# Where TensorE waits for bank 0 in the feed-forward step of a two-layer encoder trunk

## The chip, the cores and the metric

The kernel runs on one core of one Trainium2 chip. Its five engines (TensorE for matmuls, VectorE, ScalarE, GpSimd and SyncE) each work through an instruction queue of their own and wait for one another through semaphores. The metric is the device time of one execution in microseconds (us), as the median of several runs. In the profile PE is TensorE, PEld its weight loads, DVE VectorE, ACT ScalarE, POOL GpSimd and SP SyncE.

## The reference

The input x is 256 rows (positions) of 1024 values, float32. Two layers are computed; each has a half-step feed-forward, an attention block with two kinds of heads, and a second half-step feed-forward, each followed by a layer norm.

```python
D_MODEL = 1024; SEQ = 256; DEPTH = 2; D_FF = 2816; FFN_RESIDUAL = 0.5

def swiglu(x, w_gate, w_up, w_down):
    return (jax.nn.silu(x @ w_gate) * (x @ w_up)) @ w_down

for l in range(DEPTH):
    x = layer_norm(ALPHA * x + FFN_RESIDUAL * swiglu(x, ffn1_w_gate[l], ffn1_w_up[l], ffn1_w_down[l]), ...)
    h = x @ w_in[l]
    ...
    x = layer_norm(ALPHA * x + mixed @ w_out[l], ...)
    x = layer_norm(ALPHA * x + FFN_RESIDUAL * swiglu(x, ffn2_w_gate[l], ffn2_w_up[l], ffn2_w_down[l]), ...)
```

Here `mixed` is the output of eight stick-breaking heads and eight chunked softmax heads, each head normalised. The change lies in the feed-forward alone.

## The kernel before

**Precision.** Every float32 factor is split into a high part in a type that TensorE takes at full rate and a low part, the rest. A product is three matmuls: high by high, low by high and high by low. ScalarE makes the high parts (`w_hi`, `h_hi`) by copies, VectorE the low parts (`w_lo`, `h_lo`) by subtractions, and SyncE loads the weights in units of 128 x 2048 values into `raw`.

**One feed-forward.** There are four of them (function `ffn(l, f, count)`, layers l = 0, 1 and f = 0, 1). The 2816 hidden values are worked on in 11 groups of 256, one group a step. A step j has, for 256 hidden values: the gate `x @ w_gate`, the up product `x @ w_up`, `h = silu(gate) * up`, and the down product of the h of an earlier group. The down products of nine groups are done in a Winograd-like form of seven products (numbered 1 to 7, `product(m)`), each of three 512-column matmuls into an own PSUM bank (1 to 7) that accumulates over the steps.

**What sets the order.** The order on TensorE is written out by hand. Gate and up of step j from 2 on are computed in halves of 128 hidden values (`gate_half`, `up_half`, each 16 matmuls made by `wide_half`, eight of 512 columns and eight of 256), and all four halves of a step are written into the same PSUM bank, bank 0. So each half has to wait until ScalarE has copied the half before it out of the bank:

- `copy_gate(j, c)`, line 626, copies gate half c into `gate_sums` (a part of `soft_t`) and counts up `gate_copied`, two per step;
- `copy_up(j, c)`, line 638, copies up half c into `ez` and counts up `up_copied`.

Between the halves stand the products of the down side, which don't touch bank 0. A step runs on TensorE as: gate half 0; parts of products 6 and 4; gate half 1; products 2 and 1 (six matmuls); up half 0; product 3 and two matmuls of 5; up half 1; the last of 5, product 7 and the first of 6. The second half of that list, from products 2 and 1 on, is the function `step`. Its start waits for `hlo_done` (the low half of h, VectorE line 1133) and for `lo_part` (low weights of products 1 to 3). The wait for `gate_copied` stands in `up_half`, ahead of up half 0.

Steps 2 to 7 are a loop on TensorE (`pe.Fori(2, SF - 1)`, SF = 9), step 8 is written out behind it. Step 1 stands ahead of the loop: its bank 0 holds the gate of the next group, computed in one piece by `gate(1)`, and is emptied by a SiLU on ScalarE (line 570, `silu_done`); there `up_half(1, 0, first=True)` waits for `silu_done`.

In the profile all matmuls of `wide_half` and `product` have line 1568, that of the helper `plain`; `columns` has lines 1424 to 1426.

Of the kernel before, what the change touches and what calls it, by code (L numbers as in the profile page):

```python
# [126 lines left out]
def trunk(nc, x_in, first_in, stream, ln_gb, mix_g, rel_band, out):  # L127
    ctx = ExitStack()
    with ctx:
# [6 lines left out]
        def sem(name):  # L136
            return ctx.enter_context(nc.semaphore(name))
# [92 lines left out]
        silu_done = sem("silu_done")  # L230
# [15 lines left out]
        gate_copied = sem("gate_copied")  # L246
# [58 lines left out]
        def split(l, rel):  # L305

            return l * UNITS + (rel + 4)
# [4 lines left out]
        def it(l, f, j):  # L312

            return l * (2 * FP) + (f * FP) + j

        def seven_step(l, f, j):

            return (2 * l + f) * SF + j

        def wide_gate(l, f, j):  # L320

            return (2 * l + f) * (SF - 2) + (j - 2)

        def wide(l, f, j):

            return (2 * l + f) * SF + (j - 1)
# [1094 lines left out]
        def _(pe):  # L1421
# [153 lines left out]
            def ffn(l, f, count):  # L1575
                base = FFN_BASE[f]

                def gate(j):
                    pe.wait_ge(silu_done, it(l, f, j) + 1)
                    pe.wait_ge(up_copied, 2 * wide(l, f, j) + 2)  # L1580
                    columns(l, base + 3 * j + 2, 2, bank[0])

                def wide_half(slot, c):
                    for kc in range(KC):
                        w = at(slot, slice(kc * 256 + c * P, kc * 256 + (c + 1) * P))
                        if kc % 2 == 0:
                            plain(bank[0][:, :], w_hi[:, w], xT[:, :, kc, :], start=kc == 0)
                            last = plain(bank[0][:, 0:T], w_lo[:, w], xT_hi[:, kc, :])
                        else:
                            plain(bank[0][:, 0:T], w_lo[:, w], xT_hi[:, kc, :])  # L1590
                            last = plain(bank[0][:, :], w_hi[:, w], xT[:, :, kc, :], stop=kc == KC - 1)
                    return last

                def gate_half(j, c):

                    if c == 0:
                        pe.wait_ge(lo_ready, split(l, base + 3 * j + 2))
                        pe.wait_ge(up_copied, 2 * wide(l, f, j) + 2)
                    else:
                        pe.wait_ge(gate_copied, 2 * wide_gate(l, f, j) + 1)  # L1600
                    wide_half(2, c).then_inc(unit_used if c else gate_first, 1)

                def up_half(j, c, first=False):

                    if c == 0:
                        if first:
                            pe.wait_ge(silu_done, it(l, f, j) + 2)
                        else:
                            pe.wait_ge(gate_copied, 2 * wide_gate(l, f, j) + 2)
                        pe.wait_ge(up_lo_first, (2 * l + f) * (SF - 1) + j)  # L1610
                    else:
                        pe.wait_ge(lo_ready, split(l, base + 3 * j + 3))
                        pe.wait_ge(up_copied, 2 * wide(l, f, j + 1) + 1)
                    wide_half(0, c).then_inc(unit_used if c else up_first, 1)

                def product(m, start=False, signal=None, parts=(0, 1, 2)):

                    a, b = WINOGRAD[m]
                    w = at(1, seven(b))
                    h = (h_hi[:, a, :], h_hi[:, a, :], h_lo[:, a, :])  # L1620
                    d = (w_hi[:, w], w_lo[:, w], w_hi[:, w])
                    for i in parts:
                        last = plain(M[m][:, :], h[i], d[i], start=start and i == 0,
                                     stop=signal is m_done and i == 2)
                    if signal is not None:
                        last.then_inc(signal, 1)

                def rest(stop=False):

                    product(6, signal=m_done if stop else None, parts=(1, 2))  # L1630
                    product(4, signal=unit_used)

                def step(j, stop=False, first=False):
                    n = seven_step(l, f, j)
                    finished = m_done if stop else None
                    pe.wait_ge(hlo_done, it(l, f, j) + 1)
                    pe.wait_ge(lo_part, 2 * n + 1)
                    product(2)
                    product(1, signal=finished)
                    up_half(j, 0, first)  # L1640
                    product(3, signal=None if stop else pure_used)
                    pe.wait_ge(lo_part, 2 * n + 2)
                    product(5, parts=(0, 1))
                    up_half(j, 1)
                    product(5, signal=finished, parts=(2,))
                    product(7, signal=m_done if stop else parts_used)
                    pe.wait_ge(lo_ready, split(l, base + 3 * j + 4))
                    product(6, parts=(0,))

                def step_with_gate(j, stop=False):  # L1650
                    gate_half(j, 0)
                    rest()
                    gate_half(j, 1)
                    step(j, stop)

                if count == 0:
# [17 lines left out]
                for i, m in enumerate(order):  # L1674
# [7 lines left out]
                        pe.wait_ge(hf_done, it(l, f, 1) + 1)  # L1682
                    product(m, True, {3: pure_used, 7: parts_used, order[6]: unit_used}.get(m))
                gate(1)
                step(1, first=True)
                with pe.Fori(2, SF - 1) as j:
                    step_with_gate(j)
                step_with_gate(SF - 1, stop=True)
                rest(stop=True)

# [191 lines left out]
            for l in range(DEPTH):  # L1882
                ffn(l, 0, phase(l, 0))
                attention(l)
                ffn(l, 1, phase(l, 2))
# [69 lines left out]
```

## Time and profile before

| what | us |
|---|---|
| median of 3 runs | 962.36 (962.33 to 965.61) |
| the profiled execution, its own time | 965.61 |
| its span in the profile | 963.9 |
| TensorE busy | 951.2 (99%) |
| VectorE busy | 846.6 (88%) |
| ScalarE busy | 631.7 (66%) |
| GpSimd busy | 21.0 (2%) |
| TensorE's granted clock, mean | 0.996 of full |

The span is the time from the first to the last recorded instruction; the rest of the execution's time lies around it. Busy times of TensorE are modelled at the end of each matmul, since matmuls are pipelined: a row that says 0.39 us can be followed 0.23 us later by the next. For TensorE the distance from start to start is therefore the measure. In a timeline the bracket at the end of a row names the idle time ahead of the instruction and what ended it.

### The profile page before, as it was taken

How to read it: one execution, taken by the hardware profiler on the slowest of the kernel's cores; microseconds unless marked ns; L12 is line 12 of the kernel's file. 1: busy time of each engine (PE TensorE's matmuls, PEld its weight loads, DVE VectorE, ACT ScalarE, POOL GpSimd, SP SyncE). 2: the span in 40 equal slices, each digit the busy share in tenths (PEclk: the TensorE clock that was granted, in tenths of full speed). 3: DMA queues.
4: the chain of work that ended last, by engine and by line, in shares of the span. 5: the costliest groups of instructions: out<-in, count | busy, mean ns of one | idle time of the engine just before them, and what ended most of it. 6: DMA issues, size and time to landing. Idle time of an engine off the chain costs nothing.

```text
span 963.9 us, 15664 instructions
## 1 busy us (share of the span) xinstructions
PE 951.2 (99%) x5610; PEld 829.0 (86%) x5610; DVE 846.6 (88%) x1097; ACT 631.7 (66%) x759; POOL 21.0 (2%) x53
## 2 busy tenths in 40 slices
PE   9999999999999999999999999999999999999996
PEld 9978888899788988888998888898997889888885
DVE  6999998965798999998989999988558989999986
ACT  6556666557885667676566666655678756767653
POOL 0000000001000000000000000000010000000000
PEclk9999999999999999999999999999999999999999
DMA  8575744663335555555636575544633446555554
GB/s 317 206 260 204 276 176 175 218 242 108 132 115 191 208 192 219 176 220 203 224 98 224 203 274 205 212 158 198 219 133 101 172 164 217 219 179 215 178 186 156
DMA packets 34655, 187.31 MB, mean 194 GB/s; under 512 B 3888, under 2 KB 3888, under 8 KB 19504
## 3 DMA queue, kind: packets, MB, share of 16 engines
q1 hardware_dynamic: 33120, 177.22, 51.6%
q0 software_dynamic: 1488, 9.45, 2.5%
q8 instruction: 31, 0.51, 0.2%
q14 instruction: 16, 0.13, 0.0%
HBM read 185.61 MB, written 1.05 MB: 194 GB/s over the span
## 4 chain that ended last, share of the span: by engine, by line
PE 88%; DVE 8%; DMA 2%; issue 1%; ACT 1%; DVEq 0%; SPq 0%; ACTq 0%
PE bank L1568 58%; PE bank L1424 10%; PE bank L1426 9%; PE bank L1425 9%; DMA raw<-stream 1%; DVE w_lo L940 1%; PE bank L1487 1%; DVE w_lo L897 1%; DVE xn L993 1%; DVE stick_t L919 1%; DVE w_lo L906 1%; PE bank L1798 1%; DVE xn L1012 1%; DVE w_lo L959 0%; DVE qT L1027 0%
## 5 line engine op out<-in xcount | busy, mean ns | idle before, releaser
L1568 PE MATMUL bank<-xT,w_hi 128*128 128x512 f32 (+1 forms) x1056 | 335.1, 386 | 0.9 <-ACT w_hi L882 0.8
L1568 PEld LDWEIGHTS bank<-xT,w_lo 128*128 128x128 f32 x1008 | 187.7, 189 | 41.6
L497 ACT ACTIVATE w_hi<-raw 128x2048 fp32r<-128x2048 f32 x116 | 221.6, 1910 | 1.4 <-DMA raw<-stream 1.0
L1568 PE MATMUL bank<-xT,w_lo 128*128 128x256 f32 x1008 | 197.3, 279 | 0.0
L1568 PEld LDWEIGHTS bank<-xT,w_hi 128*128 128x128 f32 x1056 | 168.1, 189 | 6.3 <-issue 1.5
L1424 PE MATMUL bank<-xT,w_hi 128*128 128x256 f32 x496 | 140.9, 284 | 0.0
L1426 PE MATMUL bank<-xT,w_lo 128*128 128x256 f32 x496 | 140.4, 283 | 0.0
L1425 PE MATMUL bank<-xT,w_hi 128*128 128x256 f32 x496 | 140.4, 283 | 0.0
L897 DVE TENSOR_TENSOR w_lo<-raw,w_hi 128x2048 fp32r<-128x2048 f32 x54 | 123.5, 2287 | 10.2 <-ACT w_hi L497 10.0
L638 ACT ACTIVATE ez<-bank 128x512 f32<-128x512 f32 x64 | 38.4, 600 | 106.1 <-PE bank L1568 106.1
L1568 PE MATMUL bank<-w_hi,h_hi 128*128 128x512 f32 x252 | 98.9, 393 | 2.5 <-DVE h_lo L1133 2.5
L1568 PE MATMUL bank<-w_lo,h_hi 128*128 128x512 f32 x252 | 98.8, 392 | 0.0
L1568 PE MATMUL bank<-w_hi,h_lo 128*128 128x512 f32 x252 | 98.6, 391 | 0.0
L1424 PEld LDWEIGHTS bank<-xT,w_hi 128*128 128x128 f32 x496 | 95.1, 192 | 1.4 <-issue 0.7
L1425 PEld LDWEIGHTS bank<-xT,w_hi 128*128 128x128 f32 x496 | 95.1, 192 | 0.7
L1426 PEld LDWEIGHTS bank<-xT,w_lo 128*128 128x128 f32 x496 | 95.1, 192 | 0.0
L912 DVE TENSOR_TENSOR w_lo<-raw,w_hi 128x2048 fp32r<-128x2048 f32 x30 | 68.7, 2290 | 18.5 <-ACT w_hi L497 18.5
L906 DVE TENSOR_TENSOR w_lo<-raw,w_hi 128x1024 fp32r<-128x1024 f32 x64 | 77.8, 1221 | 2.0
L501 ACT ACTIVATE w_hi<-raw 128x1536 fp32r<-128x1536 f32 x36 | 53.6, 1489 | 19.9 <-DMA raw<-stream 9.3
L940 DVE TENSOR_TENSOR w_lo<-raw,w_hi 128x1536 fp32r<-128x1536 f32 x36 | 63.1, 1752 | 0.8 <-ACT w_hi L501 0.8
L626 ACT ACTIVATE soft_t<-bank 128x512 f32<-128x512 f32 x56 | 33.6, 600 | 38.1 <-PE bank L1568 38.1
L1568 PEld LDWEIGHTS bank<-w_hi,h_hi 128*128 128x128 f32 x252 | 47.3, 188 | 10.9 <-issue 3.1
(187 smaller groups left out, 1561.9 us busy)
## 6 DMA issues: line engine op xcount, KB each, us to landing
raw<-stream SPq DMA_DIRECT2D x110, 1024.0 KB, 4.8
raw<-stream SPq DMA_DIRECT2D x110, 512.0 KB, 4.5
lnp<-ln_gb POOLq DMA_DIRECT2D x6, 1024.0 KB, 5.3
band<-rel_band POOLq DMA_DIRECT2D x2, 1024.0 KB, 9.7
xn<-x POOLq DMA_DIRECT2D x1, 1024.0 KB, 7.1
out<-xn SPq DMA_DIRECT2D x4, 256.0 KB, 2.0
qT<-first SPq DMA_DIRECT2D x2, 384.0 KB, 4.3
kT<-first SPq DMA_DIRECT2D x2, 384.0 KB, 5.4
```

The costliest lines, as they stand in the source:

```text
L497: nc.scalar.activation(w_hi[:, at(slot if into is None else into)], raw[:, slot, :], ACT.Copy).then_inc(hi_ready, 1)
L501: nc.scalar.activation(w_hi[:, at(1, seven(0, 3))], raw[:, 1, 512:2048], ACT.Copy).then_inc(hi_part, 1)
L626: nc.scalar.activation(gate_sums[:, c, :], bank[0][:, :], ACT.Copy).then_inc(gate_copied, 1)
L638: nc.scalar.activation(ez[:, c, :], bank[0][:, :], ACT.Copy).then_inc(up_copied, 1)
L897: nc.vector.tensor_tensor(w_lo[:, at(slot)], raw[:, slot, :], w_hi[:, at(slot)].bitcast(F32), ALU.subtract).then_inc(lo_ready, 1)
L906: nc.vector.tensor_tensor(lo_c, raw_c, hi_c.bitcast(F32), ALU.subtract).then_inc((up_lo_first, lo_ready)[c], 1)
L912: nc.vector.tensor_tensor(w_lo[:, at(into)], raw[:, slot, :], w_hi[:, at(into)].bitcast(F32), ALU.subtract).then_inc(lo_ready, 1)
L940: nc.vector.tensor_tensor(w_lo[:, c], raw[:, 1, 512:2048], w_hi[:, c].bitcast(F32), ALU.subtract).then_inc(lo_part, 1)
L1424: nc.tensor.matmul(o, w[0], x[0], start=start, stop=False, skip_group_check=again)
L1425: nc.tensor.matmul(o, w[0], x[1], start=False, stop=False, skip_group_check=again)
L1426: return nc.tensor.matmul(o, w[1], x[0], start=False, stop=stop, skip_group_check=again)
L1568: return nc.tensor.matmul(o, w, x, start=start, stop=stop, skip_group_check=True)
```

## The change

The wait for the emptied bank 0 is taken out of `up_half(j, 0)` and put ahead of `step(j)`, so ahead of products 2 and 1. For steps 2 to 8 this is the wait for `gate_copied`, for step 1 that for `silu_done`. The counts that are waited for are the same. No matmul, copy, transfer or buffer is added, removed or moved against another.

```diff
-                def up_half(j, c, first=False):
+                def up_half(j, c):
 
                     if c == 0:
-                        if first:
-                            pe.wait_ge(silu_done, it(l, f, j) + 2)
-                        else:
-                            pe.wait_ge(gate_copied, 2 * wide_gate(l, f, j) + 2)
                         pe.wait_ge(up_lo_first, (2 * l + f) * (SF - 1) + j)
                     else:
...
-                def step(j, stop=False, first=False):
+                def step(j, stop=False):
...
                     product(2)
                     product(1, signal=finished)
-                    up_half(j, 0, first)
+                    up_half(j, 0)
...
                     gate_half(j, 1)
+                    pe.wait_ge(gate_copied, 2 * wide_gate(l, f, j) + 2)
                     step(j, stop)
...
                 gate(1)
-                step(1, first=True)
+                pe.wait_ge(silu_done, it(l, f, 1) + 2)
+                step(1)
```

On TensorE, in the loop of steps 2 to 7, the rows from the last matmul of gate half 1 (bank 0) over products 2 and 1 (banks 2 and 1) to the first of up half 0 stood like this before:

```order
L1568 MATMUL bank0<-xT,w_hi 128x512
L1636 REGISTER_ALU
L1637 ISA [waits hlo_done]
L1568 MATMUL bank2<-w_hi,h_hi 128x512 [waits lo_part]
L1568 MATMUL bank2<-w_lo,h_hi 128x512
L1568 MATMUL bank2<-w_hi,h_lo 128x512
L1568 MATMUL bank1<-w_hi,h_hi 128x512
L1568 MATMUL bank1<-w_lo,h_hi 128x512
L1568 MATMUL bank1<-w_hi,h_lo 128x512
L1609 REGISTER_ALU
L1568 MATMUL bank0<-xT,w_hi 128x512 [waits up_lo_first,gate_copied]
```

and stand like this now:

```order
L1568 MATMUL bank0<-xT,w_hi 128x512
L1650 REGISTER_ALU
L1632 REGISTER_ALU [waits gate_copied]
L1633 ISA [waits hlo_done]
L1568 MATMUL bank2<-w_hi,h_hi 128x512 [waits lo_part]
L1568 MATMUL bank2<-w_lo,h_hi 128x512
L1568 MATMUL bank2<-w_hi,h_lo 128x512
L1568 MATMUL bank1<-w_hi,h_hi 128x512
L1568 MATMUL bank1<-w_lo,h_hi 128x512
L1568 MATMUL bank1<-w_hi,h_lo 128x512
L1568 MATMUL bank0<-xT,w_hi 128x512 [waits up_lo_first]
```

The wait for `gate_copied` has moved up past six matmuls and sits on a register instruction that computes the count for the wait on `hlo_done`; the matmuls themselves stand in the same order.

On TensorE at step 1, from the last matmuls of `gate(1)` to the first of the up half, it was before:

```order
L1426 MATMUL bank0<-xT,w_lo 128x256
L1568 MATMUL bank2<-w_hi,h_hi 128x512 [waits lo_part,hlo_done]
L1568 MATMUL bank2<-w_lo,h_hi 128x512
L1568 MATMUL bank2<-w_hi,h_lo 128x512
L1568 MATMUL bank1<-w_hi,h_hi 128x512
L1568 MATMUL bank1<-w_lo,h_hi 128x512
L1568 MATMUL bank1<-w_hi,h_lo 128x512
L1568 MATMUL bank0<-xT,w_hi 128x512 [waits up_lo_first,silu_done]
```

and is now:

```order
L1426 MATMUL bank0<-xT,w_lo 128x256
L1568 MATMUL bank2<-w_hi,h_hi 128x512 [waits lo_part,hlo_done,silu_done]
L1568 MATMUL bank2<-w_lo,h_hi 128x512
L1568 MATMUL bank2<-w_hi,h_lo 128x512
L1568 MATMUL bank1<-w_hi,h_hi 128x512
L1568 MATMUL bank1<-w_lo,h_hi 128x512
L1568 MATMUL bank1<-w_hi,h_lo 128x512
L1568 MATMUL bank0<-xT,w_hi 128x512 [waits up_lo_first]
```

Here too only the wait moved, from the up half to product 2. The rows of VectorE, ScalarE and SyncE are the same in both kernels.

## Rows read from the trace of the kernel before

**Rows 1.** The page: busy times (share of the span), then the chain's shares.

```profile
PE 951.2 (99%) x5610; PEld 829.0 (86%) x5610; DVE 846.6 (88%) x1097; ACT 631.7 (66%) x759; POOL 21.0 (2%) x53
...
PE 88%; DVE 8%; DMA 2%; issue 1%; ACT 1%; DVEq 0%; SPq 0%; ACTq 0%
```

**Rows 2.** Busy time by stretch: length, PE, PEld, DVE, ACT, POOL, clock, DMA.

```profile
0.00:14.80 14.80, 12.65 (x93) 12.50 (x94) 8.08 (x19) 9.72 (x21) 1.71 (x14) 1.00 0.88 322
59.00:62.00 3.00, 3.00 (x10) 2.43 (x10) 2.93 (x5) 0.63 (x1) 0.00 (x0) 0.50 0.97 343
64.00:120.00 56.00, 56.00 (x301) 48.07 (x300) 52.41 (x69) 38.54 (x39) 2.42 (x5) 1.00 0.67 240
340.00:452.00 112.00, 112.00 (x600) 96.21 (x599) 107.18 (x134) 76.07 (x78) 0.00 (x0) 1.00 0.57 204
533.00:560.00 27.00, 26.43 (x139) 22.45 (x139) 26.09 (x33) 17.83 (x18) 0.00 (x0) 1.00 0.52 187
```

**Rows 3.** Timeline, 74 to 77.3 us: start, length, engine, line, operation, idle before.

```profile
74.12 1.08 DVE L1133 TENSOR_TENSOR h_lo<-soft_t,h_hi 128x896 fp32r<-128x896 f32 x1
...
75.42 0.40 PE L1568 MATMUL bank<-xT,w_hi 128*128 128x512 f32 x1
...
75.65 0.39 PE L1568 MATMUL bank<-w_hi,h_hi 128*128 128x512 f32 x1
...
75.85 0.60 ACT L626 ACTIVATE soft_t<-bank 128x512 f32<-128x512 f32 x1 [0.88 <-PE bank L1568]
75.88 0.39 PE L1568 MATMUL bank<-w_lo,h_hi 128*128 128x512 f32 x1
...
77.02 0.39 PE L1568 MATMUL bank<-xT,w_hi 128*128 128x512 f32 x1
```

**Rows 4.** Timeline, 55.6 to 63 us: step 2 of the first feed-forward.

```profile
56.12 0.60 ACT L626 ACTIVATE soft_t<-bank 128x512 f32<-128x512 f32 x1 [0.63 <-PE bank L1568]
...
56.81 1.08 DVE L1133 TENSOR_TENSOR h_lo<-soft_t,h_hi 128x896 fp32r<-128x896 f32 x1
...
58.03 0.49 PE L1568 MATMUL bank<-w_hi,h_hi 128*128 128x512 f32 x1 [1.95 <-DVE h_lo L1133]
...
58.83 0.58 PE L1568 MATMUL bank<-w_hi,h_hi 128*128 128x512 f32 x1
...
62.71 0.40 PE L1568 MATMUL bank<-xT,w_lo 128*128 128x256 f32 x2
```

**Rows 5.** Timeline, 532.6 to 534.5 us: step 2 of the third feed-forward.

```profile
532.58 1.08 DVE L1133 TENSOR_TENSOR h_lo<-soft_t,h_hi 128x896 fp32r<-128x896 f32 x1
...
533.27 0.60 ACT L626 ACTIVATE soft_t<-bank 128x512 f32<-128x512 f32 x1 [0.80 <-PE bank L1568]
...
533.80 0.19 PEld L1568 LDWEIGHTS bank<-w_hi,h_hi 128*128 128x128 f32 x1 [0.88 <-issue]
533.80 0.49 PE L1568 MATMUL bank<-w_hi,h_hi 128*128 128x512 f32 x1 [0.57 <-DVE h_lo L1133]
...
534.13 0.39 PE L1568 MATMUL bank<-w_lo,h_hi 128*128 128x512 f32 x1
```

**Rows 6.** Timeline, 38 to 40.4 us: step 1 of the first feed-forward.

```profile
38.35 1.08 DVE L1133 TENSOR_TENSOR h_lo<-soft_t,h_hi 128x896 fp32r<-128x896 f32 x1
...
39.48 0.50 PE L1568 MATMUL bank<-w_hi,h_hi 128*128 128x512 f32 x1
...
39.69 0.60 ACT L570 ACTIVATE scratch<-bank 128x512 f32<-128x512 f32 x1 [0.52 <-PE bank L1426]
```

**Rows 7.** The chain in order of time, 53.1 to 58.2 us: start, length, what.

```profile
53.29 0.06 DVEq L1217
```

**Rows 8.** Timeline, 337.2 to 338.7 us: step 1 of the second feed-forward.

```profile
337.40 0.40 PE L1568 MATMUL bank<-w_hi,h_hi 128*128 128x512 f32 x1
...
337.66 0.60 ACT L570 ACTIVATE scratch<-bank 128x512 f32<-128x512 f32 x1 [2.44 <-PE bank L1426]
```

**Rows 9.** Timeline, 4.9 to 6 us: the first matmuls on weights.

```profile
5.80 0.48 PE L1568 MATMUL bank<-xT,w_hi 128*128 128x256 f32 x2 [0.80 <-ACT w_hi L882]
```

## The prediction

> **What bounds the kernel now.** I read the page's busy times first. TensorE is busy for 951.2 of the 963.9 us of the span, VectorE for 846.6, ScalarE for 631.7 [rows 1]. The busy share of TensorE alone proves little, because matmul ends are modelled, so the chain that ended last came next: 88% of it is TensorE and 8% VectorE [rows 1]. The third view is busy time by stretch. From 64 to 120 us and from 340 to 452 us, inside two of the four feed-forward loops, TensorE is busy in every microsecond at full clock. VectorE has 107.18 of 112 us there and ScalarE 76.07 [rows 2]. The fourth view settles it: in the timeline the starts of 512-column matmuls lie 0.23 us apart without a break, across the place that the change touches as well [rows 3]. So there TensorE waits for nothing, and each microsecond that it is made to wait is a microsecond of the kernel, until something else was late there anyway.
>
> **What the change does at one step.** In steps 2 to 8 the second half of the gate ends with the matmul that starts at 75.42. Products 2 and 1 follow at 75.65, six matmuls that neither read nor write bank 0, and the up half, which writes bank 0, comes at 77.02 [rows 3]. The wait for ScalarE's copy of bank 0 stands today ahead of the up half. The copy runs from 75.85 to 76.45 [rows 3], so it is done 0.57 us before 77.02: the wait costs nothing, and its cover is the 1.37 us of products 2 and 1. The change puts the wait ahead of that cover. Nothing is added or taken away, and the product 2 of each step must now wait for the end of the copy.
>
> The price of one such wait, for the steps inside the loop:
> - From the old start to the end of the copy: 76.45 - 75.65 = 0.80 us. The copy can't come sooner, as it needs the last gate matmul, and ScalarE stood idle for 0.88 us ahead of it [rows 3], so it isn't late for want of ScalarE either. Seven steps in each of four feed-forwards make 28 such copies; all but the two named below stand to product 2 as this one does, to 0.01 us.
> - From the end of what is waited for to the restart: the trace of before has TensorE waiting on such a queue twice, both times for the low half of h, line 1133. It ended at 56.81 + 1.08 = 57.89 and the matmul started at 58.03; at 532.58 + 1.08 = 533.66, and it started at 533.80. That is 0.14 us [rows 4, 5]. In code without a loop it was 0.05 us (39.43 to 39.48) [rows 6]. I take 0.14 in the loop and 0.10 outside.
> - The moved wait now sits on a register operation that stands ahead of the waiting ISA row, so one more small instruction is behind it on the path. No register row of TensorE shows its price; on VectorE's queue one took 0.06 us [rows 7]. Bounds 0 and twice that, 0.12; I take 0.07, and nothing outside the loop.
> - The first matmul after a wait has no weights loaded: at 533.80 weight load and matmul start together, and the next matmul follows after 0.33 us in place of 0.23 [rows 5]. That is 0.10 us more.
>
> A wait in the loop is thus 0.80 + 0.14 + 0.07 + 0.10 = 1.11 us, one outside 0.80 + 0.10 + 0.10 = 1.00. For the last term the Trainium skill (TensorE: Matmul & The Clock Gate, section Architectural detail) says that TensorE's queue may pull weight loads ahead of matmuls in flight. If it could pull one past this wait, the 0.10 would go at all 29 places and the sum below would be 2.9 us smaller; the trace has the load at 533.80 held back with its matmul [rows 5], so I keep the term.
>
> **The waits that are not paid in full.** Step 2 of the first feed-forward: TensorE stood 1.95 us until 58.03, for VectorE, while the copy ended at 56.72 [rows 4]. VectorE works back to back there, on weights and h that don't depend on how far TensorE is by this microsecond. With the step 1 delay of below TensorE comes 0.91 us later, the copy ends at 57.63 and would let TensorE go at 57.84, still ahead of 58.03. Cost 0. Step 2 of the third feed-forward (533.80) waits for VectorE too, but only 0.57 us [rows 5]; it is costed with its step 1 below. The other 26 waits are full ones: 22 in the loop (5, 6, 5 and 6 in the four feed-forwards), 22 x 1.11 = 24.4, and 4 behind it (step 8 is written out), 4 x 1.00 = 4.0.
>
> **Step 1.** Its wait is for the SiLU that empties bank 0 (line 570), and it moves ahead of products 2 and 1 in the same way. In the second feed-forward product 2 started at 337.40 and the SiLU ended at 337.66 + 0.60 = 338.26 [rows 8]: 0.86 + 0.10 + 0.10 = 1.06 us, and the same in the fourth, together 2.1. In the first it started at 39.48, just behind the wait for h, and the SiLU ended at 40.29 [rows 6]: 0.91 us late, swallowed whole by the idle time before 58.03. In the third start and SiLU stand as in the second, so it is 1.06 us late as well [rows 8]; there the copy of step 2 ends at 533.87 + 1.06 = 534.93, TensorE goes at 534.93 + 0.21 = 535.14 in place of 533.80: 1.3 us for both waits of this feed-forward.
>
> Sum: 24.4 + 4.0 + 2.1 + 1.3 = **31.8 us**. What hangs on TensorE is ScalarE's later copies, then VectorE's sums, the next weights and the loads behind them; all of these come later by the same amount as TensorE and have the same time for their work, so nothing else turns into a bound. No other engine's order is changed.
>
> **One thing that could come back.** Behind the 1.95 us of idle time the granted clock of TensorE was at half (1.2 GHz) from 59 to 62 us [rows 2]. From 58.83 to 62.71 TensorE did ten units of 0.23 us (a 512-column matmul, or two of 256) in 3.88 us, a loss of 1.6 us [rows 4]. With the idle time now split into about 1.0 us at step 1 and 1.0 at step 2, this fall may not come. Against the profiled execution (965.6 us, span 963.9) the sum is then 965.6 + 31.8 - 1.6 = 995.8, its span 994.1. The median of the runs is 962.36, 3.25 below that execution; a fall of the clock that the other runs lack would explain half of this. I therefore take the 1.6 off the profiled execution alone and set the forecast at 962.4 + 31.8 = 994.2; if the other runs had that fall too, it is 992.6.
>
> **The rivals.**
> - The clock falls at the new idle times. For it: the clock did fall behind 1.95 us of idle [rows 2, 4], and each fall costs 1.6 us. At all 28 it would be 45 us, about 1039 us; at three 999. Against it: 0.57 us of idle at 533 left it at 1.00 [rows 2, 5], as did 0.80 us at 5.80 [rows 2, 9]. The new idle times, about 0.9 us, are much nearer to these. The Trainium skill (same page, section A second HAM failure mode: psum-queue depth-cycling) describes a kernel in which TensorE idled briefly between groups of matmuls and the clock swung between its two levels; by that rule the time would be this rival's. Chance 0.08.
> - The restart is cheaper: 0.05 us to the start, no price for the register, and weights there in time. Then 26 waits are 0.85 each, 22.1, with 1.8 for two step 1 waits and 1.1 for the third feed-forward: 25.0, or 987.4. Chance 0.08.
> - Not slower: TensorE isn't the bound in the loops, and VectorE is. Matmul ends are modelled, and VectorE has 107 of 112 us; were each step set by h or low weights, a wait on a copy would use time that TensorE has anyway, and from 1.1 us of such slack per step on the time stays at 962.4. Against it: h was ready at 75.20, 0.45 us before product 2 started [rows 3], and starts are spaced by the columns alone. Where VectorE was late, at 58.03 and 533.80, it shows as a gap. Chance 0.03, which includes that the wait is met early because its count was reached before: it asks for both copies of the step, so I hold that for all but excluded.
>
> **How the numbers follow.** Forecast 0.81: 994.2. The low end is that of the cheap restart less the clock's 1.6, 986; the high end takes a register at 0.12 and a first matmul at 0.15 late, 26 x 1.21 + 2.3 + 1.6 = 35.4 or 998, and falls of the clock at two or three places, 1002. Outside are the falls everywhere and the case of no loss. A measurement of this kernel can tell about 0.5% (5 us) from no change. Slower 0.97, within 0.5% 0.02, faster 0.01.
>
> **What would show it.** In the changed kernel product 2 starts behind the second gate copy (line 626) in 27 of 28 steps, with an idle time of TensorE of about 0.8 to 0.9 us and ScalarE's copy as its releaser; the 16 us between one step and the next become 17; the matmul behind is 0.33 us later; at 58 the wait stays with h, line 1133, and is near 1 us. The clock stays at 1.00 in the loops. The forecast is wrong if the idle times are there but the step isn't longer, if the restart takes over 0.3 us, or if the clock shows halves.

## The result, and the profile after

| | before | changed |
|---|---|---|
| median | 962.73 us (962.33 to 965.61) | 996.46 us (996.01 to 996.95) |
| ratio to before, 95% interval | | 1.0343 [1.0323, 1.0365] |
| span of the profiled execution | 963.9 us | 994.4 us |
| TensorE busy | 951.2 us | 958.2 us |
| VectorE busy | 846.6 us | 849.0 us |

The change makes the kernel 33.7 us slower, 1.9 us more than the sum of 31.8. The kernel before has four executions here and had three ahead of the prediction, which is why its median reads 962.73 and not 962.36. A second comparison (run 12 below) gave 996.36 us and a ratio of 1.0345 [1.0331, 1.0359].

The page of the changed kernel, its busy times and its chain, answers to [rows 1]:

```profile
PE 958.2 (96%) x5610; PEld 828.1 (83%) x5610; DVE 849.0 (85%) x1097; ACT 632.0 (64%) x759; POOL 21.0 (2%) x53
...
PE 92%; DVE 4%; ACT 3%; issue 1%; DMA 1%; DVEq 0%; POOL 0%; ACTq 0%; SPq 0%; POOLq 0%
```

The busy times have hardly moved, and the span is 30 us longer. ScalarE's share of the chain went from 1% to 3%: that is the copy of bank 0, now on the path. The list of waits of the changed kernel, those of TensorE, with engine and line waited for, us in total, how often, and the longest:

```profile
PE bank L1568 <- ACT soft_t L626: 23.5, 28, 0.9
PE bank L1568 <- ACT scratch L570: 3.0, 4, 0.7
```

28 waits for the gate copy and 4 for the SiLU: every place that the change touched. Of the 28, the 24 in the loop have an idle time of 0.86 to 0.90 us and the 4 of step 8 one of 0.69. The waits for the low half of h (line 1133), which TensorE had twice before [rows 4, 5], are gone from the list. The stretches that answer to [rows 2], with length, PE, PEld, DVE, ACT, POOL, clock, DMA:

```profile
64.00:120.00 56.00, 53.42 (x283) 45.09 (x282) 50.22 (x65) 35.83 (x36) 2.31 (x5) 1.00 0.67 233
340.00:452.00 112.00, 106.03 (x563) 89.70 (x563) 102.33 (x124) 69.43 (x71) 0.00 (x0) 1.00 0.53 187
```

TensorE did 563 matmuls in the 112 us in which it did 600 before, at the same full clock. VectorE and ScalarE did less as well (102.33 for 107.18 and 69.43 for 76.07 us): they follow TensorE. One step in the loop, the timeline that answers to [rows 3]:

```profile
71.78 1.08 DVE L1133 TENSOR_TENSOR h_lo<-soft_t,h_hi 128x896 fp32r<-128x896 f32 x1
...
73.08 0.40 PE L1568 MATMUL bank<-xT,w_hi 128*128 128x512 f32 x1
...
73.52 0.60 ACT L626 ACTIVATE soft_t<-bank 128x512 f32<-128x512 f32 x1 [0.88 <-PE bank L1568]
...
74.33 0.19 PEld L1568 LDWEIGHTS bank<-w_hi,h_hi 128*128 128x128 f32 x1 [1.17 <-issue]
74.34 0.49 PE L1568 MATMUL bank<-w_hi,h_hi 128*128 128x512 f32 x1 [0.86 <-ACT soft_t L626]
...
74.67 0.40 PE L1568 MATMUL bank<-w_lo,h_hi 128*128 128x512 f32 x1
```

The last gate matmul starts at 73.08, and product 2 would have started at 73.31. It starts at 74.34, 0.22 us behind the end of the copy (74.12), and the matmul behind it comes after 0.33 in place of 0.23 us: 1.03 + 0.10 = 1.13 us. The weight load of product 2 starts with its matmul; in the kernel before it started at 75.42, 0.23 us ahead of its matmul. h was ready at 72.86 and had nothing to do with it. The 0.22 us can be taken apart, since the trace has the two small instructions of TensorE's queue as well: behind the end of the copy at 74.12 the register operation of line 1632 starts at 74.15, the waiting instruction of line 1633 at 74.24 and the matmul at 74.34. The waits at step 1 (343.26) and at step 2 of the first feed-forward (57.26) answer to [rows 8] and [rows 4]:

```profile
55.50 1.08 DVE L1133 TENSOR_TENSOR h_lo<-soft_t,h_hi 128x896 fp32r<-128x896 f32 x1
...
56.44 0.60 ACT L626 ACTIVATE soft_t<-bank 128x512 f32<-128x512 f32 x1 [0.88 <-PE bank L1568]
...
57.26 0.49 PE L1568 MATMUL bank<-w_hi,h_hi 128*128 128x512 f32 x1 [0.86 <-ACT soft_t L626]
...
342.61 0.60 ACT L570 ACTIVATE scratch<-bank 128x512 f32<-128x512 f32 x1 [2.43 <-PE bank L1426]
...
343.26 0.50 PE L1568 MATMUL bank<-w_hi,h_hi 128*128 128x512 f32 x1 [0.75 <-ACT scratch L570]
```

The second is as costed. The first isn't: h was ready at 56.58, and the copy (57.04) was what ended last.

### The profile page after: what moved, and what is told of

It is laid out like the page before. It is cut to its first block, busy times and chain, and to the rows that moved or that the text cites. A ratio compares the mean times of both kernels' runs of the same rounds, so it can differ in the third digit from the quotient of the medians.

```text
span 994.4 us, 15644 instructions
## 1 busy us (share of the span) xinstructions
PE 958.2 (96%) x5610; PEld 828.1 (83%) x5610; DVE 849.0 (85%) x1097; ACT 632.0 (64%) x759; POOL 21.0 (2%) x53
## 4 chain that ended last, share of the span: by engine, by line
PE 92%; DVE 4%; ACT 3%; issue 1%; DMA 1%; DVEq 0%; POOL 0%; ACTq 0%; SPq 0%; POOLq 0%
PE bank L1568 62%; PE bank L1424 10%; PE bank L1426 9%; PE bank L1425 9%; ACT soft_t L626 2%; PE bank L1487 1%; DVE xn L993 1%; DVE xn L1012 1%; DMA raw<-stream 1%; PE bank L1796 1%; DVE w_lo L897 0%; DVE qT L1027 0%; DVE w_lo L959 0%; ACT scratch L542 0%; DVE xn L1067 0%
## 5 line engine op out<-in xcount | busy, mean ns | idle before, releaser
L1568 PE MATMUL bank<-w_hi,h_hi 128*128 128x512 f32 x252 | 101.8, 404 | 26.5 <-ACT soft_t L626 23.5
```

The source lines that it names most:

```text
L1568: return nc.tensor.matmul(o, w, x, start=start, stop=stop, skip_group_check=True)
```

## The experiments

Ten runs tell the causes apart; two more repeat a kernel. The comparisons named with "before" are with the kernel before on the same chip.

**1. The waits of steps 2 to 8 alone.**

```diff
                     if c == 0:
                         if first:
                             pe.wait_ge(silu_done, it(l, f, j) + 2)
-                        else:
-                            pe.wait_ge(gate_copied, 2 * wide_gate(l, f, j) + 2)
...
                     gate_half(j, 1)
+                    pe.wait_ge(gate_copied, 2 * wide_gate(l, f, j) + 2)
                     step(j, stop)
```

> Only the 28 waits of steps 2 to 8 (gate_copied) are moved; the SiLU wait of step 1 stays with the up half. Theory (each moved wait is paid by itself on TensorE, 24 at 1.13 us in the loop and 4 at 0.96 behind it, as the trace of the changed kernel shows): 27.1 + 3.8 = 31.0 us over 962.7, of which the 0.6 us of slack at step 2 of the third feed-forward may be swallowed: 993 to 994. Rival (the step 1 waits cost nothing, since a later wait swallows them): 996.5, as the whole change.

Measured: 993.11 us against 963.93, ratio 1.0308 [1.0294, 1.0322]. These 28 waits are nine tenths of the loss: by the spans 991.4 - 961.2 (run 9) = 30.2 of 33.2 us. The trace also shows what scatters. In the second feed-forward VectorE stood 2.19 us for a weight load (line 919), and TensorE then 1.73 us for h at step 2; the trace of run 5 has 2.17 and 1.73 us there, that of run 9 none.

**2. The waits of step 1 alone.**

```diff
-                step(1, first=True)
+                pe.wait_ge(silu_done, it(l, f, 1) + 2)
+                step(1, first=True)
```

(and in `up_half` only the wait for `gate_copied` is left)

> Only the 4 waits of step 1 (silu_done) are moved. Theory: 1.0 us each in the second and fourth feed-forward, in full; in the first and third up to 0.6 us of each is swallowed where step 2 waits for the low half of h anyway: 2.8 to 3.6 us, 965.5 to 966.3. Rival (swallowed everywhere): 962.7. Rival (one of the waits sets off a fall of TensorE's clock): over 967 with half clock behind it.

Measured: 965.52 against 963.93, ratio 1.0017 [1.0009, 1.0026], so 1.6 us, less than the lowest value expected. Part of that miss may be the kernel before, whose 17 executions on this chip go from 961.94 to 965.55: against the 962.73 of the first comparison the 965.52 are 2.8 us more. By its trace against that of run 9, from the SiLU of step 1 to that of the last group (line 570), the second and fourth feed-forward are 1.2 us longer each (128.63 and 128.60 against 127.42 and 127.40), the first and third 0.1 (129.17 and 128.60 against 129.04 and 128.49). Together that is 2.6 us. In the first and third the delay was swallowed nearly whole, not up to 0.6 us of it.

**3. The wait between product 2 and product 1.**

```diff
                     product(2)
+                    if first:
+                        pe.wait_ge(silu_done, it(l, f, j) + 2)
+                    else:
+                        pe.wait_ge(gate_copied, 2 * wide_gate(l, f, j) + 2)
                     product(1, signal=finished)
```

(taken out of `up_half`)

> The wait stands between product 2 and product 1, so three matmuls (0.69 us) cover it in place of six or none. Theory (TensorE pays the time from its arrival to the end of the copy, then 0.05 us for the wait on the matmul itself and 0.10 for the weights): 0.80 - 0.69 + 0.05 + 0.10 = 0.26 us at 28 places and 0.32 at 4: 8.6 us, 971. Rival (a wait that is met late costs about 1.1 us wherever it stands): 996. Rival (the cover is enough because the weights of product 1 are loaded meanwhile): 963 to 966.

Measured: 971.88 us, ratio 1.0082 [1.0067, 1.0097]. The timeline of one step:

```profile
73.05 0.60 ACT L626 ACTIVATE soft_t<-bank 128x512 f32<-128x512 f32 x1 [0.88 <-PE bank L1568]
73.08 0.39 PE L1568 MATMUL bank<-w_lo,h_hi 128*128 128x512 f32 x1
73.31 0.39 PE L1568 MATMUL bank<-w_hi,h_lo 128*128 128x512 f32 x1
...
73.70 0.50 PE L1568 MATMUL bank<-w_hi,h_hi 128*128 128x512 f32 x1
74.05 0.40 PE L1568 MATMUL bank<-w_lo,h_hi 128*128 128x512 f32 x1
```

The copy ends at 73.65 and product 1 starts at 73.70, 0.16 us late (73.54 was due), plus 0.12 for the matmul behind it. So the wait costs what is left of the copy when TensorE arrives (0.11 us), and 0.17 us for stopping at all: 0.28 us in place of 1.13. The 0.69 us of cover account for 0.69 of the 0.85 us saved. The rest is the place of the wait, which sits on the matmul itself here, as in run 4; and against run 4 the distance from step to step is 16.24 in place of 16.91 us, 0.67 less.

**4. The moved wait as the last of three.**

```diff
                     pe.wait_ge(hlo_done, it(l, f, j) + 1)
                     pe.wait_ge(lo_part, 2 * n + 1)
+                    if first:
+                        pe.wait_ge(silu_done, it(l, f, j) + 2)
+                    else:
+                        pe.wait_ge(gate_copied, 2 * wide_gate(l, f, j) + 2)
                     product(2)
```

(taken out of `up_half`)

> As the changed kernel, but the moved wait is the last of the three ahead of product 2, so that it sits on the matmul itself and the register operation and the wait for h are behind TensorE when the copy ends. Theory (the 0.23 us between the end of the copy and the matmul inside the loop is mostly the small instructions between; outside the loop it is 0.05): 24 x 0.18 = 4.3 us less than the changed kernel, 992.2, with 0.05 us from copy to matmul in the loop too. Rival (the 0.23 us is how long ScalarE's signal takes to reach TensorE in a loop): 996.5 and 0.23 us.

Measured: 992.71 us, ratio 1.03 [1.0287, 1.0313], 3.7 us less than the changed kernel. Its timeline:

```profile
73.52 0.60 ACT L626 ACTIVATE soft_t<-bank 128x512 f32<-128x512 f32 x1 [0.88 <-PE bank L1568]
...
74.17 0.50 PE L1568 MATMUL bank<-w_hi,h_hi 128*128 128x512 f32 x1 [0.69 <-ACT soft_t L626]
```

Copy and matmul stand as in the changed kernel (73.52), and the matmul starts 0.05 us behind the copy in place of 0.22. So ScalarE's signal takes no longer than that; the other 0.17 us were the register operation and the separate waiting instruction behind it in TensorE's queue. Outside the loop, at the four steps 8 and the four steps 1, the time went up from 0.05 to 0.14 us, since the wait there now sits on a separate waiting instruction (start at 158.68, matmul at 158.79). Together that is 24 x 0.17 - 8 x 0.09 = 3.4 us; the four feed-forwards, from SiLU to SiLU as in the table of run 9, are 3.45 us shorter in all, and the rest of the 3.7 lies in the scatter outside them.

**5 and 6. One more copy ahead of the second gate copy**, in the kernel before and in the changed one.

```diff
+                    if c == 1:
+                        nc.scalar.activation(sp_hi[:, 0, :], bank[0][:, :], ACT.Copy)
                     nc.scalar.activation(gate_sums[:, c, :], bank[0][:, :], ACT.Copy).then_inc(gate_copied, 1)
```

> The kernel before, with one more copy of bank 0 (0.49 us, into a buffer that nothing reads there) on ScalarE ahead of the second gate copy in steps 2 to 8. Theory (0.57 us of cover stand between the end of the copy and the up half): nearly all is hidden, the copy ends 0.08 us before the up half: 0 to 0.15 us at 28 places, 964 to 968. Rival (ScalarE or what follows it has no slack): 13.7 us, 977.6.

> The changed kernel with the same additional copy. Theory (the copy lies bare on TensorE's path): 28 x 0.49 = 13.7 us, 1010.2, with about 1.35 us of idle time at each place. Rival (the clock falls behind idle times of this length): 1.6 us more for each fall, up to 1055. Rival (the wait is not what TensorE pays for): 996.5.

Measured: 966.22 us in the kernel before (ratio 1.0033 [1.0018, 1.0047], 3.3 us) and 1009.27 us in the changed one (1.0481 [1.0463, 1.0498]), 12.8 us over it. The first lies in the range expected, the second 0.9 us under its value. The same 0.49 us of ScalarE's work is nearly free where six matmuls cover the copy (a step in the loop takes 16.01 in place of 15.91 us) and is paid at 28 places where nothing does (17.54 in place of 17.08 us). The changed kernel's idle time there, and a stretch of its clock (columns as above):

```profile
75.92 0.49 PE L1570 MATMUL bank<-w_hi,h_hi 128*128 128x512 f32 x1 [1.35 <-ACT soft_t L628]
```

```profile
360.00:480.00 120.00, 110.70 (x582) 93.38 (x581) 104.35 (x129) 76.15 (x81) 0.00 (x0) 1.00 0.50 182
```

At 1.35 us of idle time per step (1.18 at step 8) the clock stays at full speed.

**7 and 8. One more subtraction ahead of each low half of h**, on VectorE, in both kernels.

```diff
                     dve.wait_ge(hhi_done, it(l, f, j) + 1)
+                    nc.vector.tensor_tensor(flat(sp_lo)[:, 0:896].rearrange('p (i t) -> p i t', i=7),
+                                            hs[:, 1:8, :], h_hi[:, :, :].bitcast(F32), ALU.subtract)
                     nc.vector.tensor_tensor(h_lo[:, :, :], hs[:, 1:8, :], h_hi[:, :, :].bitcast(F32),
```

> The kernel before, with one more subtraction of 128x896 (1.0 us, into a buffer that nothing reads there) on VectorE ahead of each low half of h. Theory (h was ready 0.45 us before product 2 and will be 0.55 late): 0.55 + 0.14 + 0.10 = 0.79 us at some 28 places, 22 us, 986. Rival (VectorE's whole work is the bound of a step, 16.3 us against 15.93): 0.4 at 28, 11 us, 975. Rival (VectorE has time): 964.

> The changed kernel with the same additional subtraction. Theory (both waits end at the same matmul and the copy ends later, 0.80 us behind the old start against 0.55 for h): 0 to 2 us over 996.5, up to 998.5, so that some 10 us are left to the same edit of the kernel before. Rival (the two waits add up): 1018. Rival (VectorE bounds the step in both): the same time for both, about 986 to 998.

Measured: 994.74 us in the kernel before (1.0336 [1.0319, 1.0354], 31.8 us) and 1002.19 in the changed one (1.0408 [1.039, 1.0425], 5.7 us over it). In the loops it went as the theory has it. Kernel before, then changed kernel:

```profile
75.83 1.08 DVE L1134 TENSOR_TENSOR h_lo<-soft_t,h_hi 128x896 fp32r<-128x896 f32 x1
...
76.56 0.60 ACT L626 ACTIVATE soft_t<-bank 128x512 f32<-128x512 f32 x1 [0.88 <-PE bank L1569]
...
77.05 0.49 PE L1569 MATMUL bank<-w_hi,h_hi 128*128 128x512 f32 x1 [0.53 <-DVE h_lo L1134]
```

```profile
77.16 1.09 DVE L1134 TENSOR_TENSOR h_lo<-soft_t,h_hi 128x896 fp32r<-128x896 f32 x1
...
77.89 0.60 ACT L626 ACTIVATE soft_t<-bank 128x512 f32<-128x512 f32 x1 [0.88 <-PE bank L1569]
...
78.72 0.49 PE L1569 MATMUL bank<-w_hi,h_hi 128*128 128x512 f32 x1 [0.86 <-ACT soft_t L626]
```

In the first, h (76.91) ends last and the wait for it costs 0.8 us a step; in the second h comes as late, but the copy ends later still (78.49), and a step stays at 17.08 us, as without the subtraction. Two waits at one matmul don't add up. Both totals missed high, mainly for one reason: at step 2 of each feed-forward VectorE is working back to back, and the three more subtractions of groups 0 to 2 arrive there in one. TensorE's idle time there became 2.84 us in the first feed-forward of run 7 and 2.10 us in the other three; in run 8 it was 2.84, 1.47, 1.82 and 1.46 us, where the changed kernel has 0.86. That VectorE has no time there, though it has some in the loop, was the step left out. Falls of TensorE's clock to half add to it, 1.6 us each by run 10: the trace of run 7 has one, behind the 2.10 us of the second feed-forward, and that of run 8 two, behind the 2.84 and the 1.82 us. The profiled execution of run 8 is the slowest of its four, 1004.32 against the median of 1002.19, so the other executions may hold fewer of them.

**9. The kernel before, a second trace.**

> The kernel before once more, for a second trace. Theory (the late h at 58.03, the idle time of 1.95 us and the fall of the clock behind it belong to the one execution that was profiled, whose load issued at 26.18 took 6.94 us): a span near 961, no half clock in the loops, TensorE at step 2 of the first feed-forward idle under 1 us. Rival (they belong to the kernel): span 963.9 again with the half clock from 59 to 62 us.

Measured: span 961.2 us (time 962.95). Step 2 of the first feed-forward, answering to [rows 4], and the stretch behind it:

```profile
56.01 0.60 ACT L626 ACTIVATE soft_t<-bank 128x512 f32<-128x512 f32 x1 [0.88 <-PE bank L1568]
56.10 1.08 DVE L1133 TENSOR_TENSOR h_lo<-soft_t,h_hi 128x896 fp32r<-128x896 f32 x1
...
57.32 0.49 PE L1568 MATMUL bank<-w_hi,h_hi 128*128 128x512 f32 x1 [1.35 <-DVE h_lo L1133]
```

```profile
58.00:62.00 4.00, 4.00 (x23) 3.42 (x22) 3.93 (x6) 1.26 (x3) 0.20 (x1) 1.00 1.01 343
```

No half clock, so the fall belonged to the one execution. The idle time didn't vanish: 1.35 us are the kernel's own (the traces of runs 1 and 5, where step 1 is untouched, have 1.36 and 1.35), and the other 0.6 came with the one late execution. The theory had under 1 us here and missed.

With this trace the changed kernel can be set against an undisturbed one, stage by stage. Each stage goes from one start of the SiLU of line 570 to the next, in microseconds:

| from SiLU to SiLU | before (run 9) | changed | difference | forecast |
|---|---|---|---|---|
| feed-forward 1 | 129.04 | 136.47 | 7.43 | 6.55 |
| attention, layer 0 | 166.07 | 166.61 | 0.54 | 0 |
| feed-forward 2 | 127.42 | 136.40 | 8.98 | 8.72 |
| between the layers | 52.23 | 52.20 | 0.0 | 0 |
| feed-forward 3 | 128.49 | 136.39 | 7.90 | 7.89 |
| attention, layer 1 | 166.09 | 166.08 | 0.0 | 0 |
| feed-forward 4 | 127.40 | 136.36 | 8.96 | 8.72 |

The four feed-forwards carry 33.3 us. The 0.54 us in the first attention is scatter: in the second trace of the changed kernel that stage took 166.23 and the one of layer 1 166.62.

**10. Two more copies in the changed kernel**, for idle times of 1.8 us.

```diff
+                    if c == 1:
+                        for _ in range(2):
+                            nc.scalar.activation(sp_hi[:, _, :], bank[0][:, :], ACT.Copy)
                     nc.scalar.activation(gate_sums[:, c, :], bank[0][:, :], ACT.Copy).then_inc(gate_copied, 1)
```

> The changed kernel with two more copies of bank 0 ahead of the second gate copy in steps 2 to 8: idle times of TensorE of about 1.85 us, near the 1.95 us behind which the clock was seen to fall. Theory (idle time is paid as such and the clock stays): 28 x 0.98 = 27.4 us, 1024. Rival (the clock falls behind such an idle time): 1.6 us more for each fall, up to 1069, with half clock in the loops.

Measured: 1040.87 us, one execution, 44.4 us over the changed kernel. One wait, and two stretches, the first behind that wait and the second behind the next one:

```profile
94.91 0.49 PE L1571 MATMUL bank<-w_hi,h_hi 128*128 128x512 f32 x1 [1.84 <-ACT soft_t L629]
```

```profile
95.50:98.50 3.00, 3.00 (x11) 2.42 (x10) 2.93 (x4) 1.50 (x2) 0.00 (x0) 0.57 1.02 381
...
114.50:118.00 3.50, 3.48 (x18) 3.01 (x19) 3.43 (x5) 2.11 (x2) 0.00 (x0) 1.00 0.31 128
```

Behind 11 of the 28 idle times TensorE ran at 1.2 GHz for a while (0.57 is a mean over the end of one level and the other), behind the other 17 it didn't. All 11 are among the 24 idle times of 1.84 to 1.87 us in the loop; the 4 of step 8 are 1.66 us long and had no fall. 28 x 0.98 = 27.4 us for the copies and 11 x 1.6 = 17.6 for the clock make 45.0 against 44.4 measured. So the rival on the clock is a real one at idle times of 1.84 us, and was none at 0.86 or 1.35. Length alone doesn't decide: at 1.84 us less than half of them had a fall, and in run 7 the 2.84 us and two of three times 2.10 us had none.

**11. A try at the idle time that the kernel before has.**

```diff
-                def low_parts(j):
+                def low_parts(j, h_first=False):
                     split_up_lo(l, base + 3 * j + 3, 0)
                     split_differences_lo(l, f, j)
+                    if h_first:
+                        low_h(j)
                     split_up_lo(l, base + 3 * j + 3, 1)
-                    low_h(j)
+                    if not h_first:
+                        low_h(j)
...
-                with dve.Fori(2, SF - 1) as j:
+                low_parts(2, h_first=True)
+                next_unit(2)
+                with dve.Fori(3, SF - 1) as j:
```

> The kernel before with one order changed on VectorE: in step 2 of each feed-forward the low half of h is made ahead of the second half of the up weights' low part (1.14 us), which is needed only at the second up half. Theory (at step 2 of the first and third feed-forward TensorE waits for h by itself, 1.35 and about 0.8 us, in every execution): h comes 1.1 us earlier there, 1.1 + 0.8 = 1.9 us less, 961, ratio 0.998. Rival (what is late there is the weight chain behind h, and TensorE waits for the low weights in its place): no change, 1.000.

Measured: 962.47 against 962.77 us, ratio 0.9997 [0.9988, 1.0006]. No change. TensorE's waits for VectorE in this kernel, and the step behind:

```profile
55.50 0.49 PE L1573 MATMUL bank<-w_hi,h_hi 128*128 128x512 f32 x1 [0.22 <-DVE h_lo L1133]
```

```profile
70.77 1.08 DVE L1133 TENSOR_TENSOR h_lo<-soft_t,h_hi 128x896 fp32r<-128x896 f32 x1
...
71.99 0.49 PE L1573 MATMUL bank<-w_hi,h_hi 128*128 128x512 f32 x1 [0.30 <-DVE h_lo L1133]
```

The idle time at step 2 fell from 1.35 to 0.22 us, and TensorE now waits for h at step 3, where it hadn't. By stages the first and third feed-forward gained 0.54 and 0.61 us (128.50 and 127.88) and the second and fourth lost 0.39 and 0.43 (127.81 and 127.83). Neither theory named this: it isn't one instruction in the wrong place, but VectorE as a whole behind at the start of a feed-forward, and TensorE, less held up at step 2, meets the rest of that lateness one step on.

**12. The changed kernel once more.**

> The changed kernel once more, with five rounds against the kernel before on the chip of the run above. Theory (the two parts share slack at step 2 of the first and third feed-forward, so the whole costs a little more than its parts, 1.0308 and 1.0017): 1.033 to 1.035. Rival (the parts simply add up): 1.0325.

Measured: 996.36 us, ratio 1.0345 [1.0331, 1.0359], in the range of the theory; the rival's 1.0325 lies just outside. The sum of the parts comes from another chip and has an uncertainty of its own of some 0.15%, so the ratios alone don't decide. The traces point the same way: in the third feed-forward run 1 is 6.84 us longer than the kernel before, run 2 0.11, both together 7.90; in the first 6.90, 0.13 and 7.43. In the fourth, which has no such slack, the parts make 9.11 us and the whole 8.96.

## Why the prediction was right, and where it wasn't

The forecast was 994.2 in 986 to 1002; measured are 996.46. By its steps:

- **TensorE bounds the loops.** Right. Runs 5 to 8 show it from both sides: work added on ScalarE or VectorE costs where it passes what TensorE has ahead of it, and else next to nothing (0.10 us a step in run 5). The rival that VectorE is the bound is out: in run 8 VectorE does 1 us more in each step, and the step isn't longer.
- **The price in the loop, 1.11 us.** Measured 1.13: 0.81 to the end of the copy, 0.22 to the restart (costed 0.21), 0.10 for weights that aren't loaded. The split of the restart holds too. With the wait on the separate waiting instruction it took 0.14 us again in run 9 (h ready at 57.18, matmul at 57.32), and the register operation adds 0.08, costed 0.07. The prediction took that term from VectorE and said that no register row of TensorE shows it; the traces do hold such rows, and in the changed kernel's 0.09 us lie between the register operation and the next instruction. Run 4 takes away both small instructions and 0.17 us go. Outside the loop the price was 0.96 for 1.00, since the restart took 0.05 and not 0.10. The cheap restart (987.4) is ruled out for the loop. From step to step the loop became 1.15 to 1.17 us longer (17.06 and 17.08 against 15.91), 0.02 to 0.04 more than the wait alone.
- **Step 1, 1.06 us.** Measured 1.01 (343.26 against 342.35, and 0.10), again the restart.
- **The third feed-forward.** 7.90 us against 7.89, but in part by luck. The forecast's 1.3 us for steps 1 and 2 rested on an idle time of 0.57 us ahead of 533.80; run 9 has 0.82 there, and against it the two waits cost 1.09 us. The steps of the loop made up for that by being 1.15 us longer and not 1.11.
- **Step 2 of the first feed-forward, "cost 0".** This step failed. The text had TensorE's wait for h keep 58.03 as its end and swallow both delays. In the changed kernel the copy ends that wait, as at the other 27 places, and the two waits cost 0.56 us there. The idle time of 1.95 us in [rows 4] was taken for the kernel's, and 0.6 us of it belonged to one execution: the second trace has 1.35. Counted from the SiLU of step 1, h was ready after 18.20 us in the first trace, after 17.04 in the second and after 17.05 in the changed kernel, where the copy ended after 17.51. The margin was thin as well: the text let TensorE go at 57.84 and left out the 0.10 us for the weights of step 1, so 57.94 against 58.03. The first feed-forward is 0.88 us longer than forecast in all; the 0.32 us beyond this step lie in the loop.
- **The clock's 1.6 us.** Taken off the profiled execution alone, and rightly so: run 9 has no fall. The changed kernel's span was forecast at 994.1 and is 994.4, but by two errors that cancel: the 1.4 us that the sum lacks against the spans (994.4 - 961.2 = 33.2 us), and the other 1.1 us by which the first trace of the kernel before is longer than the second (963.9 - 1.6 against 961.2), which I hadn't taken off.
- **The clock at the new idle times.** It stayed at 1.00 at 0.86 us, as expected from the idle times near it. The Trainium skill (TensorE: Matmul & The Clock Gate, section A second HAM failure mode: psum-queue depth-cycling) has short idle times between groups of matmuls drive the clock down. The trace of the changed kernel disagrees at 0.86 us and that of run 6 at 1.35; that of run 10 agrees at 1.84 us, in 11 of 24 cases.

Of the 1.9 us between the forecast and the measured difference, 0.9 lie in the first feed-forward and 0.5 in the second and fourth, where six steps became 1.15 us longer and not 1.11; the rest is within the scatter of the two medians.

## What to carry to other kernels

A wait for a buffer belongs right ahead of the first instruction that touches it, and a look at what stands between gives its price beforehand: the time from the engine's arrival to the end of what it waits for, plus the restart. Where several engines feed one instruction, only the one that ends last is paid, so the same edit can cost 31.8 us in one version of a kernel and 5.7 us in another, as the subtraction of runs 7 and 8 did. An idle time seen in a single trace should be looked for in a second one before a delay is booked against it.

## What the runs showed of the hardware

- From the end of a ScalarE copy to TensorE's next matmul took 0.05 us when the wait sat on the matmul, 0.14 us when it sat on a separate waiting instruction ahead of it, and 0.22 us when a register operation with the wait and a separate waiting instruction lay between (runs 3 and 4 against the changed kernel). The matmul after it came 0.10 to 0.12 us late each time, with its weight load held back to the same moment.
- TensorE's granted clock fell to 1.2 GHz behind 11 of 24 idle times of 1.84 to 1.87 us and behind none of 4 of 1.66 us, none of 28 of 1.17 to 1.35 us and none of 28 of 0.69 to 0.90 us, all in the same steps (runs 10 and 6, the changed kernel). A fall cost 1.6 us. A longer idle time didn't make it certain: one of 2.84 us had a fall in run 8 and one of 2.84 us had none in run 7.
- One more 128x512 copy in a row on ScalarE costs 0.49 us, though a single one is shown with 0.60 (runs 5 and 6).
